# How many weight units are under way: another schedule of depths for one DMA queue

## The diff under test

The set of units whose load looks six back becomes a table from unit to depth. Units G4 to G15 (26 to 37) fall from six to three. GLU0 to UP1v (38 to 59) keep six. UP12g up to, but not with, UP20g (88 to 110) go from three to four, and UP20g to the end (111 to 121) from three to six. The waits stay two to a load; only the second looks at another unit.

```diff
 AHEAD = 3
-MANY = 6
-MANY_AT = range(INDEX["G4"], INDEX["UP2g"])
+MANY = {n: 6 for n in range(INDEX["GLU0"], INDEX["UP2g"])}
+MANY |= {n: 4 for n in range(INDEX["UP12g"], INDEX["UP20g"])} | {n: 6 for n in range(INDEX["UP20g"], NU)}
@@
                     if n >= AHEAD:
-                        before = place[n - (MANY if n in MANY_AT else AHEAD)]
+                        before = place[n - MANY.get(n, AHEAD)]
                         sp.wait_ge(w_in[before[0]], 16 * before[1])
```

## What the kernel has to compute

```python
h    = rmsnorm(x);  proj = h @ w_in                      # 1024 x 3864
y_a  = nsa_attention(q, compressed, selected, window K/V, gates)   # 8 heads, 2 K/V heads
y_b  = s5_layer(u, ...);  y_b = y_b * sigmoid(y_b @ w_glu)
x    = x + (sigmoid(ga) * (y_a @ w_proj_a) + sigmoid(gb) * (y_b @ w_proj_b)) @ w_out
up   = causal_dwconv(rmsnorm(x) @ w_up)                  # 1024 x 5632, width 3
gate, val = split(up)
x    = x + (silu(gate) * val) @ w_down                   # 2816 x 1024
out  = rmsnorm(x)
```

## Where the time went without the edit

| | us |
|---|---|
| median of 2 runs | 276.09 (275.67 to 276.52) |
| profiled execution, its own time | 277.76 |
| its span, slowest core (7) | 275.9 |
| spans of all cores | 267.5 to 275.9 |
| PE (matmul) busy | 246.8 (89%) |
| PEld (weight load) busy | 202.4 (73%) |
| DVE, ACT, POOL busy | 156.6, 92.2, 65.2 |
| mean DMA rate | 263 GB/s (72.46 MB) |
| share of the chain of waits: PE, DMA, issue | 73%, 14%, 5% |

### One profiled run, no edit

One profiled execution on the slowest core, in us unless ns is written; L12 is line 12 of the kernel. 1 busy time (PEld: TensorE's weight loads), 2 busy tenths in 40 slices (PEclk: granted clock), 3 DMA queues, 4 the chain that ended last, 5 costly groups with the idle time before them and its releaser, 6 DMA issues.

```text
span 275.9 us, 9081 instructions; the slowest of 8 cores (267.5 to 275.9 us)
## 1 busy us (share of the span) xinstructions
PE 246.8 (89%) x3945; PEld 202.4 (73%) x3945; DVE 156.6 (57%) x411; ACT 92.2 (33%) x205; POOL 65.2 (24%) x119
## 2 busy tenths in 40 slices
PE   8879999999995989899999987887868999999854
PEld 8758788888995876777666867886766777778413
DVE  0569888999789247899342310233464555555612
ACT  2797549359150097421242342200200000000220
POOL 0066301311999700000899700000000000000000
PEclk9979899899996799999999999799999988888995
DMA  6996998998799977099998759898897789888831
GB/s 136 296 332 235 293 268 298 248 294 258 208 266 293 340 252 296 12 301 310 321 371 280 257 208 295 289 284 285 296 315 245 233 262 330 288 275 302 273 123 38
DMA packets 21915, 72.46 MB, mean 263 GB/s; under 512 B 2587, under 2 KB 5147, under 8 KB 21875
## 3 DMA queue, kind: packets, MB, share of 16 engines
q1 hardware_dynamic: 21587, 71.85, 80.7%
q10 hardware_dynamic: 288, 0.03, 0.1%
HBM read 70.54 MB, written 1.33 MB: 261 GB/s over the span
## 4 chain that ended last, share of the span: by engine, by line
PE 73%; DMA 14%; issue 5%; ACT 4%; DVE 2%; SPq 0%; DVEq 0%
PE bank L1059 14%; PE bank L789 12%; DMA w<-in_wst 10%; PE bank L761 7%; PE bank L763 7%; PE bank L762 7%; PE bank L975 5%; PE bank L967 4%; PE bank L1075 4%; DMA x<-in_xT 4%; PE bank L820 3%; PE bank L983 3%; PE bank L882 2%; PE bank L867 1%; ACT ttab L683 1%
## 5 line engine op out<-in xcount | busy, mean ns | idle before, releaser
L1059 PEld LDWEIGHTS bank<-h,w 128*64 128x64 f32 x1408 | 47.3, 147 | 11.1 <-issue 10.4
L1059 PE MATMUL bank<-h,w 128*64 128x66 f32 x1408 | 48.0, 232 | 5.2 <-issue 4.6
L761 PE MATMUL bank<-hh,wh 128*128 128x512 f32 x64 | 27.1, 424 | 2.8 <-DVE wl L1126 2.8
L789 PEld LDWEIGHTS bank<-hn,w 128*64 128x64 f32 x640 | 20.4, 137 | 8.1 <-issue 7.7
L763 PE MATMUL bank<-hh,wl 128*128 128x512 f32 x64 | 26.3, 411 | 0.0
L762 PE MATMUL bank<-hl,wh 128*128 128x512 f32 x64 | 26.2, 409 | 0.0
L1075 PE MATMUL bank<-w,gg 128*64 128x512 f32 x88 | 23.5, 650 | 2.6 <-DMA w<-in_wst 1.7
L748 ACT ACTIVATE sl<-cv 128x128 f32<-128x128 f32 x11 | 3.4, 310 | 59.7 <-DVE cv L1513 59.7
L789 PE MATMUL bank<-hn,w 128*64 128x66 f32 x640 | 22.5, 224 | 0.4 <-issue 0.4
L1499 DVE TENSOR_TENSOR raw<-bank,nt 128x264 f32<-128x264 f32 x11 | 4.8, 433 | 25.8 <-PE bank L1059 25.7
L158 POOL TENSOR_TENSOR tmpg<-xo,mul 128x128 f32<-128x128 f32 x24 | 9.1, 408 | 37.4 <-DVE xo L1400 36.9
(11 more groups left out here) (249 smaller groups left out, 468.9 us busy)
## 6 DMA issues: line engine op xcount, KB each, us to landing
w<-in_wst SPq DMA_DIRECT2D x122, 512.0 KB, 6.2
x<-in_xT SPq DMA_DIRECT2D x4, 512.0 KB, 10.7
uo<-uo_scr SPq DMA_DIRECT2D x8, 156.0 KB, 3.9
pre<-in_pre SPq DMA_DIRECT2D x1, 1010.0 KB, 8.9
u_scr<-uraw SPq DMA_DIRECT2D x1, 880.0 KB, 5.8
uc<-u_scr SPq DMA_DIRECT2D x1, 880.0 KB, 9.8
mask<-in_mask SPq DMA_DIRECT2D x1, 528.0 KB
cst<-in_cst SPq DMA_DIRECT2D x1, 327.5 KB, 13.1
```

Source lines behind the costliest of these rows:

```text
L761: M.matmul(out, s_hi, m_hi, start=first, stop=False)
L789: ins = M.matmul(out[cols, 0:NQ], w[:, first + k, cols], x_[:, step * k + at:step * k + at + NQ], start=(k == 0), stop=(k == n - 1), skip_ ...
L1059: ins = M.matmul(out[cols, 0:NQ], w[:, k, cols], x_[:, NQ * k:NQ * k + NQ], start=(k == 0), stop=(k == KT - 1), skip_group_check=True)
```

## On the chip

Run time went up by 0.6%.

The kernel after takes 278.12 us (median of 37 runs, 275.14 to 279.97), the kernel before 276.84 us (36 runs beside it). The ratio is 1.006, with a 95% interval of 1.0034 to 1.0087: slower by 0.6%, about 1.7 us.

What follows compares the result with a forecast made beforehand. The landing of weight units was taken to bound the late kernel, with TensorE close behind. Removing TensorE's weight waits, 0.97 + 0.73 = 1.7 us, gave 276.1 - 1.7 = 274.4 us, range 272.6 to 277.0 us.

Steps and rivals of the forecast that it cites:

- the loads get faster: Last 34 units: winning half of the difference from 290 and 284 to 330 GB/s would take 4 to 5 us less.
- the waits for weights go: Late in the kernel, slowest core: TensorE's idle times for weights, 0.97 and 0.73 us, are removed, 1.7 us in all.
- the slowest core can use only what its TensorE waited: End of the kernel: of the 4 to 5 us from faster loads, only 1.7 us of TensorE's weight waits count as gain.
- The other way out: Late in the kernel: deeper queues delay TensorE's own supply, with three new issue gaps, or a weight lands later: 279 us.
- I expect nothing: Twelve gate units, issued at about 70 to 100 us: depth three instead of six changes nothing, as the queue awaited free buffers.

## Review

### Why the prediction was wrong

**The outcome.** Loads further ahead in the queue were to remove the waits for weights late in the kernel: 274.4 us with a range of 272.6 to 277.0 us was forecast, a gain of 1.7 us. The kernel went from 276.84 to 278.12 us, ratio 1.006 (1.0034 to 1.0087). The main cause: with more weight loads under way late in the kernel, the 16 KB blocks in which TensorE gets its own instructions (one to every 256 of them, 127 or 128 matmuls with their weight loads) start to come 3.9 us after a block boundary instead of 2.1 us, and TensorE stood 8.3 us per core at the boundaries from 203 to 252 us instead of 1.0 us. With the late depths alone changed (from three to four for 23 loads, to six for the last 11), the kernel was slower by 1.2% (1.0122, 1.0054 to 1.0190), with 8.4 us of such gaps; with the gates alone changed (twelve early loads from six to three) it was faster by 1% (0.9905, 0.9846 to 0.9963).

**Held: the loads get faster.** The prediction said that deeper queues win some of the difference between 284 to 290 and 330 GB/s. From 205 to 250 us the rate was 324 GB/s on the slowest core against 275, and the last load was issued at 246.3 us instead of 260.7.

**Held: the waits for weights go.** The 0.97 and 0.73 us on the slowest core, 3.1 us in the mean of the cores, became zero on all eight.

**The step that failed: "the slowest core can use only what its TensorE waited", with nothing put against it.** The sum had the removed wait and no term for the added one. Removing 1.7 us added 7 us of "issue" gaps, in which TensorE waits for nothing that the profile shows, on the slowest core from 195 us on (3.5 to 10.6 us). Part of that was not a loss. From the start of the up-projection to the end, in the mean of the eight cores, the issue gaps grew by 6.9 us and the wait for the gate product by 1.2 us, the waits for weights fell by 3.1 us, and the stretch grew only from 85.7 to 87.9 us. The other 2.8 us of that sum came back as shorter busy time; the granted clock of 205 to 250 us was higher after than before, 0.95 against 0.86 in the mean and 0.98 against 0.87 on the slowest cores. I can't say that the gaps brought the clock back. With the gates alone changed, five cores ran that stretch at 1.00 with few gaps, and two at 0.81; with the late loads halved, seven ran at 1.00 with almost none.

**The other way out was named, with the wrong weight.** The prediction gave as the strongest way to a slower kernel that deeper queues delay TensorE's own supply and bring back the "issue" gaps, at 279 us. That is what happened, with nine gaps from 195 us on against two before. The prediction weighed two gaps that end at 188.7 and 194.6 us and noted that none come after 213 us. It passed over the two between, of 2.22 us at 205.9 us and 1.30 us at 212.7 us, the only ones in the stretch whose depth was raised. The profile before already bore it out: 31 packets on an instruction queue, one per 256 instructions, and the gaps at just those places. It was a term of the sum, not a remote risk. Two runs show that queued bytes carry it: all of the late loads at depth six gave 4.3 us of delay and 282.06 us (ratio 1.0198, 1.0133 to 1.0263), and the depths of the change with half the bytes per load gave 1.4 us of delay, 0.6 us of such gaps and a ratio of 0.9613 (0.9525 to 0.9701). That last ratio is not the price of the gaps alone, as the waits for weights and the lower clock were away too.

**"I expect nothing" of the gates also failed.** The twelve gate loads are issued at about 70 to 100 us. That a depth of three instead of six there would do nothing was argued from the weights alone: the queue stood still there for free buffers, so a slower queue loses nothing. That much was so. But the same queue delayed the instruction blocks there too. The issue gaps in the compression matmuls (the stretch before about 97 us), 2.9 us in the mean before, were 1.7 us with the gates alone at depth three, and the 840th matmul started 2.9 us earlier (96.0 against 98.9 us). The gaps are 1.2 us of these 2.9; the kernel before also had a lower granted clock from 75 to 97 us in its trace (0.88 against 0.99). Against the run with the late depths alone changed, where the clock was 0.94, the lead is 3.0 us and the gaps are 2.2 of it. So the gaps are the larger part of this gain where the clocks are close, and the rest isn't shown. Of this lead only a part reaches the end: with the full change 2.5 us there, 0.9 us at the start of the up-projection, and of the 1.6 us lost between, 1.3 us are again issue gaps (from 0.0 to 0.4 us between about 115 and 146 us, from 1.6 to 2.5 us between 165 and 185 us). So the full change is a gain in the front that the tail gives back twice over: -0.9 us and then +2.2 us in the mean of the cores, +1.3 us in all.

**How the blocks come.** Over the whole kernel 31 packets of 16,384 bytes bring TensorE's instructions, one to every 256 of them. The Trainium skill, page "Runtime: NRT & Kernel Launch", section "Instruction fetch mechanics", states that instructions come in blocks of 16 KiB, 256 of them, over a DMA queue of the sequencer's own, while the block before is executed, and calls the cost of a boundary "mostly hidden". The trace agrees on the blocks (31 packets of 16,384 bytes). It agrees on the cost only with the late loads at depth three, where 7 of 62 boundaries had a gap (14 of 63 with the gates alone changed), and not at depth four and six, where 50 of 61 had one. The page "DMA: Bandwidth & Descriptors", section "Queues, rings and completion order", states that each DMA engine takes its queues in turn, packet by packet. That a block starts later the more loads are queued (2.1, 3.9 and 4.3 us) isn't what such turns alone would lead one to expect, and here the measurement decides; no run shows where the block waits.

**What stays open.** Where the block waits, and why the gaps before the up-projection grew with the full change, where the depths are the same in both kernels. Also how much of the lower clock in the tail of the kernel before belongs to the kernel: eight executions of it beside the experiments had a mean granted clock of 0.962 (of the whole span and all cores) and a median of 276.8 us, the traced one 0.945 and 277.76 us, so a part of that lower clock may belong to the traced execution alone.

### What to carry to other kernels

Where a long unrolled stream of short matmuls shares the DMA engines with its weights, the depth of the weight queue has a price beside its gain: TensorE's own instructions come later. Look for "issue" gaps that come every 128 matmuls, set them against the wait for weights that a deeper queue would remove, and keep the queue no deeper than that wait asks for; here three was better than six for twelve loads in the front, where TensorE did not wait for a weight at either depth. A wait that is removed is a gain only after what the faster stream collides with has been put into the sum.

### What the runs showed of the hardware

- The packet with TensorE's next instruction block started 0.4 us after a boundary at the earliest on the slowest core of the kernel before, and at every boundary of the table only after the block before it had been entered. It needs 0.9 us or more of transfer and about 1.4 us from the packet's end to the first matmul. A stretch of 128 short matmuls mostly lasts 5 to 6.5 us here, which leaves 2.7 to 4.2 us (an estimate: the stretch less 0.9 and 1.4 us), so 2 us of delay are free and 4 us mostly are not.
- With the late loads halved, TensorE, nearly free of gaps and with no wait for weights, needed 75.4 us from the up-projection to the end, 10 us under the kernel before, at a clock of 1.00 on seven of eight cores. TensorE did more work in the stretch from 205 to 250 us there (1,003 matmuls on the slowest core, 936 in the kernel before) at a clock that was no lower.
- With the gates alone changed, the five cores that ran the stretch from 205 to 250 us at clock 1.00 waited 3.4 to 7.2 us for weights and the two at 0.81 only 0.5 and 0 us: at depth three the tail is close to both limits, and a faster clock turns into waiting.
